# A streaming encoder trunk: who scales the rows of the norms, and what TensorE does between rows

## What was changed

GpSimd scales rows 4, 5 and 8 to 13 of Y in norms 1 to 3. TensorE multiplies row 0 for tiles 2 and 3 before it waits for row 1, and row 1 for them before it waits for row 4. The product over the sum of squares comes behind chunk seven counted from zero, the eighth, where it came behind the seventh, in norms 1 to 3. In the down projection the splits of chunks 8 and 9 no longer stand behind the reciprocal root of the pre norm, and the swap product comes one chunk later.

```diff
@@ -286,6 +286,8 @@
         def last_chunk(phase, i, t):
             return Chunk(phase, i, tile_chunks(phase, i, t)[-1]).number + 1
 
+        BETWEEN = {1: 0, 4: 1}
+
         def gemm_first(pe, phase, s):
 
 
@@ -303,15 +305,24 @@
                     continue
                 pe.wait_ge(evacuated, tile_number(phase, 0, ch.tile) - 3)
                 pe.wait_ge(lo_done, ch.number + 1)
+            between = {} if phase == IN else BETWEEN
             for kk in range(HEAD if phase == IN else 0, a0.units):
+                if kk in between:
+                    for ch in (Chunk(phase, 0, 2), Chunk(phase, 0, 3)):
+                        if between[kk] == 0:
+                            pe.wait_ge(evacuated, tile_number(phase, 0, ch.tile) - 3)
+                            pe.wait_ge(lo_done, ch.number + 1)
+                        at = between[kk]
+                        product(pe, psum[ch.tile][:, 0:T], ch, at, H_HI[:, at, :], H_LO[:, at, :], at == 0, False)
                 pe.wait_ge(h_ready, KT * s + kk + 1)
                 for ch in (a0, a1):
                     mm = product(pe, psum[ch.tile][:, 0:T], ch, kk, H_HI[:, kk, :], H_LO[:, kk, :], kk == 0, False)
                     if kk == a0.units - 1:
                         mm.then_inc(chunk_done, 1)
             for k in range(2, 8):
-                gemm_chunk(pe, phase, 0, k, H_HI, H_LO, KT, (h_ready, KT * s) if k == 4 else None)
-                if k == (7 if phase == IN else 6):
+                rest = (len(between), UNITS) if k < 4 and between else None
+                gemm_chunk(pe, phase, 0, k, H_HI, H_LO, KT, (h_ready, KT * s) if k == 4 else None, rest)
+                if k == 7:
                     pe.wait_ge(x_summed, SUMS * (s + 1))
                     pe.matmul(psum[STAT][:, 0:T], ones[:], ssx[:], start=True, stop=True).then_inc(n_sum, 1)
 
@@ -1063,6 +1074,8 @@
                 return [(0, 1), (1, 1)] + [(k, 2) for k in range(2, KT, 2)]
             return [(0, 4), (8, 2), (4, 4), (10, 2), (12, 2), (14, 2)]
 
+        POOL_ROWS = [4, 5, 8, 9, 10, 11, 12, 13]
+        rows_scaled = sem("rows_scaled")
         BANK_ROWS = KT // 2
         ROW_BANKS = [5, 6, 7, 0, 1, 2, 3, 4]
         rows_added, rows_out = sem("rows_added"), sem("rows_out")
@@ -1072,7 +1085,7 @@
                 pe.matmul(psum[ROW_BANKS[k]][:, 0:T], ident[:], X[:, k, :], start=True, stop=False)
 
         def scaled_rows(pe, rows, scaled):
-            pe.wait_ge(y_scaled, KT * 3 + scaled)
+            pe.wait_ge(y_scaled, (KT - len(POOL_ROWS)) * 3 + scaled)
             for k in rows:
                 pe.matmul(psum[ROW_BANKS[k]][:, 0:T], ident[:], Y[:, k, :], start=False, stop=True).then_inc(rows_added, 1)
 
@@ -1167,6 +1180,12 @@
                 pe.matmul(psum[7].rearrange("p (r c) -> p r c", r=4), one, one.unsqueeze(1).to_broadcast([P, 4, P]),
                           start=True, stop=True)
 
+        def norm_pool(pool, s):
+
+            pool.wait_ge(n_rstd, stat[s, "post"] + 1)
+            for k in POOL_ROWS:
+                pool.tensor_tensor(Y[:, k, :], Y[:, k, :], RSA, ALU.mult).then_inc(rows_scaled, 1)
+
         def norm_dve(dve, s):
             post, pre = stages[s]
             groups = row_groups(s)
@@ -1192,12 +1211,15 @@
                         dve.wait_ge(evacuated, tile_number(phase, TRIPS[phase] - 1, TILES[phase] - 1) + 1)
                     else:
                         dve.wait_ge(y_weighted, KT * (s // 2))
-                dve.tensor_tensor(Y[:, rows, :], Y[:, rows, :], RSA.unsqueeze(1).to_broadcast([P, n, T]), ALU.mult)\
-                    .then_inc(y_scaled, n)
-                done += n
-                if not pre and k0 < BANK_ROWS:
-                    continue
-                dve.wait_ge(y_scaled, KT * (s - 1) + done)
+                if pre and k0 in POOL_ROWS:
+                    dve.wait_ge(rows_scaled, len(POOL_ROWS) * (s - 1) + POOL_ROWS.index(k0 + n - 1) + 1)
+                else:
+                    dve.tensor_tensor(Y[:, rows, :], Y[:, rows, :], RSA.unsqueeze(1).to_broadcast([P, n, T]), ALU.mult)\
+                        .then_inc(y_scaled, n)
+                    done += n
+                    if not pre and k0 < BANK_ROWS:
+                        continue
+                    dve.wait_ge(y_scaled, (KT - len(POOL_ROWS)) * (s - 1) + done)
                 dve.tensor_tensor(X[:, rows, :], X[:, rows, :], Y[:, rows, :], ALU.add).then_inc(x_ready, n)
                 if pre and g > 0:
                     lower(g - 1)
@@ -1437,8 +1459,9 @@
 
         def down_act(act):
             down_splits(act, split_hi, to_split("down", 0, 0))
-            pre_stat_act(act, 2)
             for t in range(4):
+                if t == 2:
+                    pre_stat_act(act, 2)
                 split_hi(act, "down", 0, 8 + t)
                 down_out_act(act, t)
             down_splits(act, split_hi, (12, 13))
@@ -1498,9 +1521,11 @@
             dve.memset(mx[:], 0.0)
             dve.memset(sums[:], 1.0).then_inc(filled, 1)
             square_sum(dve, 2)
+            down_splits(dve, split_lo, (8, 9))
             dve.wait_ge(n_rstd, stat[2, "pre"] + 1)
             for t in range(4):
-                split_lo(dve, "down", 0, 8 + t)
+                if t >= 2:
+                    split_lo(dve, "down", 0, 8 + t)
                 down_out_dve(dve, t)
             down_splits(dve, split_lo, (12, 13))
             down_out_dve(dve, 4)
@@ -1533,7 +1558,7 @@
             gemm_first(pe, "down", 2)
             for k in range(8, len(CHUNKS["down"])):
                 gemm_chunk(pe, "down", 0, k, H_HI, H_LO, KT)
-                if k == 8:
+                if k == 9:
                     pe.wait_ge(y_done, 1)
                     pe.matmul(psum[6][:, 0:T], swap[:], Y[:, 2 * LATENT, :], start=True, stop=True).then_inc(m["swapped_k"], 1)
                 if k == 11:
@@ -1837,6 +1862,7 @@
             for layer in range(2):
                 if layer == 1:
 
+                    norm_pool(pool, 2)
                     pool.wait_ge(x_summed, 3 * SUMS)
                     pool.dma_start(cache, a["cache"]).then_inc(m["cache_in"], 16 * LATENT)
                     for n in range(2):
@@ -1850,6 +1876,7 @@
                     pool.wait_ge(conv_stored, 16)
                 for half in range(2):
                     if half == 0:
+                        norm_pool(pool, 2 * layer + 1)
                         pool.wait_ge(n_rstd, stat[2 * layer + 1, "pre"] + 1)
                     ffn_pool(pool, layer, half, 0)
                     with pool.Fori(1, NI) as i:
```

## The computation

```python
def trunk(x, ...):                      # 288 tokens (256 + 32), D_MODEL 2048, two layers
    for layer in range(2):
        h = rms_norm(x, norm_w[layer, 0])
        m = hgrn2_mixer(h, ...) if layer == 0 else mla_mixer(h, ...)   # mla starts with down = h @ w_down
        x = x + rms_norm(m, norm_w[layer, 1])
        f = conv_ffn(rms_norm(x, norm_w[layer, 2]), ...)               # starts with u = h @ w_in
        x = x + rms_norm(f, norm_w[layer, 3])
```

## Baseline

| what | value |
|---|---|
| time, median of 3 executions | 2686.69 us (2686.28 to 2686.72) |
| span of the profiled execution (its own time was not kept apart from those three) | 2684.1 us |
| TensorE / VectorE / ScalarE / GpSimd busy | 99% / 66% / 49% / 15% |
| TensorE waits for VectorE's h_lo (L1181) | 7.4 us, 10 times, longest 0.9 us |
| TensorE waits for VectorE's sum ssx (L1215) at L316 | 1.0 us, 3 times |
| TensorE's products wait for VectorE's w_lo (L242) | 1.1 us, 2 times |
| chain of waits | TensorE 94%, VectorE 4%, ScalarE 1% |

### Profiler output for the unedited kernel

How to read it: one execution, slowest core, us unless ns; L and a number is a source line. 1 busy time by engine, 2 the same in 40 slices (tenths; PEclk the granted TensorE clock), 3 DMA queues, 4 the chain that set the end, 5 groups by cost and what they waited for, 6 DMA issues and landing times.

```text
span 2684.1 us, 55341 instructions
## 1 busy us (share of the span) xinstructions
PE 2665.3 (99%) x19774; PEld 2642.2 (98%) x19774; DVE 1762.4 (66%) x2908; ACT 1303.7 (49%) x2181; POOL 405.2 (15%) x792
## 2 busy tenths in 40 slices
PE   9999999999999999999999999999999999999999
PEld 9999999999999999999999999999999999999998
DVE  7888888848776534676645865548666535666644
ACT  6565666545444333444444566545444433444443
POOL 2111111101322100222200000002322101222200
PEclk9999999999999999999999999999999999999999
DMA  6444444444545555444555422344545555545553
GB/s 239 141 140 138 143 137 132 138 168 131 176 163 165 162 165 167 164 165 163 163 166 169 141 90 90 118 157 142 172 159 169 162 165 163 170 157 168 162 165 121
DMA packets 123105, 413.60 MB, mean 154 GB/s; under 512 B 13904, under 2 KB 20208, under 8 KB 123024
## 3 DMA queue, kind: packets, MB, share of 16 engines
q1 hardware_dynamic: 114912, 406.37, 47.0%
q10 hardware_dynamic: 7056, 3.21, 0.4%
q0 software_dynamic: 1056, 2.92, 0.3%
HBM read 406.97 MB, written 5.48 MB: 154 GB/s over the span
## 4 chain that ended last, share of the span: by engine, by line
PE 94%; DVE 4%; ACT 1%; issue 1%; DMA 0%; DVEq 0%; ACTq 0%; SPq 0%
PE bank L248 30%; PE bank L250 29%; PE bank L249 29%; DVE w_lo L242 1%; DVE Y L1195 1%; DVE X L1201 1%; DVE h_lo L1181 1%; PE bank L1756 1%; PE bank L828 1%; DVE Y L1215 1%; PE bank L789 0%; PE bank L796 0%; PE bank L829 0%; ACT w_hi L235 0%; PE bank L1761 0%
## 5 line engine op out<-in xcount | busy, mean ns | idle before, releaser
L248 PE MATMUL bank<-h_hi,w_hi 128*128 128x288 f32 (+1 forms) x4208 | 1262.7, 300 | 10.2 <-DVE h_lo L1181 7.4
L242 DVE TENSOR_TENSOR w_lo<-raw,w_hi 128x1024 fp32r<-128x1024 f32 (+1 forms) x784 | 952.3, 1225 | 452.7 <-ACT w_hi L235 452.3
L249 PE MATMUL bank<-h_lo,w_hi 128*128 128x288 f32 (+1 forms) x4208 | 1248.9, 297 | 0.0
L250 PE MATMUL bank<-h_hi,w_lo 128*128 128x288 f32 (+1 forms) x4208 | 1245.5, 296 | 0.0
L235 ACT ACTIVATE w_hi<-raw 128x1024 fp32r<-128x1024 f32 (+1 forms) x784 | 805.9, 1037 | 848.2 <-PE bank L250 839.6
L248 PEld LDWEIGHTS bank<-h_hi,w_hi 128*128 128x128 f32 x4208 | 789.5, 188 | 16.6 <-DVE h_lo L1181 9.9
L250 PEld LDWEIGHTS bank<-h_hi,w_lo 128*128 128x128 f32 x4208 | 792.8, 188 | 0.2
L249 PEld LDWEIGHTS bank<-h_lo,w_hi 128*128 128x128 f32 x4208 | 790.9, 188 | 0.6
L1370 POOL TENSOR_TENSOR ext<-yt,small 128x256 f32<-128x256 f32 x176 | 213.2, 1211 | 1502.2 <-ACT yt L1256 1033.9
L248 PE MATMUL bank<-g_hi,w_hi 128*128 128x288 f32 x1408 | 416.8, 296 | 0.0
L249 PE MATMUL bank<-g_lo,w_hi 128*128 128x288 f32 x1408 | 415.4, 295 | 0.0
(11 more groups left out here) (266 smaller groups left out, 2102.2 us busy)
## 6 DMA issues: line engine op xcount, KB each, us to landing
raw<-in_w_fi SPq DMA_DIRECT2D x352, 512.0 KB, 4.0
raw<-in_w_hi_in SPq DMA_DIRECT2D x128, 512.0 KB, 4.0
raw<-in_w_fo SPq DMA_DIRECT2D x128, 512.0 KB, 3.5
raw<-in_w_fo SPq DMA_DIRECT2D x64, 384.0 KB, 3.4
raw<-in_w_ho SPq DMA_DIRECT2D x32, 512.0 KB, 4.1
raw<-in_w_mo SPq DMA_DIRECT2D x32, 512.0 KB, 3.9
raw<-in_w_down SPq DMA_DIRECT2D x18, 512.0 KB, 4.4
raw<-in_w_ukv SPq DMA_DIRECT2D x16, 512.0 KB, 3.7
```

The costliest lines, as they stand in the source:

```text
L242: dve.tensor_tensor(lo, raw[:, ch.slot, 0:ch.units * P], hi.bitcast(F32), ALU.subtract).then_inc(lo_done, 1)
L248: pe.matmul(out, top[:, w], rhs_hi, start=start, stop=False)
L249: pe.matmul(out, top[:, w], rhs_lo, start=False, stop=False)
L250: return pe.matmul(out, rest[:, w], rhs_hi, start=False, stop=stop)
```

## On the chip

The edit hardly moved the run time (+0.39%).

The changed kernel takes 2697.41 us (median of 5, 2695.79 to 2698.06) against 2686.46 us before: 1.0039 times as long, with a 95% interval of 1.0028 to 1.005. The profiled execution took 2696.23 us, its span is 2694.4 us, 10.3 us more than the span of before. The busy shares hardly differ.

What follows compares the result with a forecast made beforehand. TensorE, 99% busy, was taken to bound the kernel. Gaps filled in three norms (8.4 us), slow products avoided (1 us) and sum and down splits moved (about 1 us) made 10.4 us: 2676.3 us, range 2671.5 to 2682.0 us.

Steps and rivals of the forecast that it cites:

- moving the sum saves time: Sum of squares and down splits, waited for 1.5 us in all: moving them was to save about 1 us.
- whether GpSimd would keep up: In the norms, GpSimd's eight scaled rows at 1.2 us each were to take 10 us and arrive in time.
- 2.7 us faster in each norm: VectorE loses four scalings counted at 0.68 us each, bringing a pair of rows every 1.65 us instead of 2.39.
- The way to slower that the prediction did name: Engines hinder each other, GpSimd rows take 3 us, TensorE waits before row 12: about 2700 us; slower had chance 0.04.
- that spread: GpSimd's multiply of 256 columns, 1.07 us median and 1.84 us at most, used to judge whether its rows come in time.
- third step: TensorE's gaps after rows shrink from 3.5 to about 0.7 us: 2.8 us a norm, 8.4 us in all.
- later rows and splits stay ahead of TensorE: In each norm, later rows and splits were to cause no wait, since VectorE ends its chain 2.7 us earlier.
- A clock drop avoided in norm 2: Before the down projection, fourteen products 0.24 us apart were to speed up in part once gaps are filled: 1 us.

## Review

### Why the prediction was wrong

It said 2676.3 us, 10 us faster; the kernel takes 2697.41 us, 11 us slower. Norms 1 and 3 are those ahead of the two FFNs, norm 2 is the one ahead of the down projection; the sum of squares is the one that VectorE makes in each norm (ssx) and TensorE adds up over the partitions with one product.

**The main cause: the sum of squares one chunk later.** With that product one chunk later in norms 1 and 3 and nothing else changed, the kernel before rose from 2686.4 to 2693.6 us; with it put back there in the changed kernel, 8.0 of the 11 us were gone (2697.4 to 2689.4 us). The prediction had it saving, with the down splits, 1 us, because TensorE's 0.3 us waits for ssx would go. They did go. But the product over the sum of squares also starts a chain: reciprocal root, scaled outputs, convolution, and, behind the convolution in VectorE's program, the split of the weights' fourth chunk in the second trip (a trip is one round over four tiles of outputs). That chain is 13.0 us long and TensorE had 13.4 us of other work for it. The slack was 0.4 us and the move took 3.2 us, so TensorE now stands 2.7 us in each FFN. In layer 1's FFN, where the clock stayed up behind that pause, 3.0 us are lost; in layer 0's, where about a dozen products behind it ran at the low clock (0.44 us for 0.29, granted clock 0.69 from 662 to 666 us), 4.3 us. The step that failed is that moving the sum saves time: what waits for the moved product was never followed to its end, and it waits 13 us behind the place of the edit.

**The second cause: GpSimd holds up VectorE.** The prediction asked only whether GpSimd would keep up. It did, at 1.01 us a row where 1.2 us was taken. VectorE was taken to be 2.7 us faster in each norm, four scalings at 0.68 us. Instead, in the 8.3 us in which both work, each of its operations lasted 0.4 to 0.6 us longer (0.45 us became 1.05 us), 4.2 us in sum. The scalings saved even more than forecast, 0.86 us each and 3.4 us a norm, but not enough; with a wait of 0.60 us for ScalarE, which the faster rows now left without a pause, VectorE's chain in norm 1 ended 1.5 us later. The hold falls on the first rows, just where TensorE has nothing else: it stood 2.75 us for row 0. So the step that failed here is a cost put at nothing, what GpSimd's work does to VectorE's. Eight GpSimd multiplies on tiles that nobody else used, added to the kernel before, had the same effect on VectorE and cost 13.0 us, 4.3 us a norm; with VectorE scaling all rows again, the changed kernel took 4.7 us less. The way to slower that the prediction did name, both engines hindering each other, had the right kind of trouble at the wrong engine and row: GpSimd three times slower and late at row 12, against VectorE slowed to half its speed at row 0. Its 2700 us lies near the 2697 us measured, but by chance: it had no part for the FFNs, which lost most. The sign stood in the kernel before: GpSimd's multiply of 256 columns took 0.74 us alone and up to 1.84 us, and VectorE's g_lo of 288 columns 1.00 us for 0.45 when it started beside one. The prediction took that spread for GpSimd's own.

The Trainium skill, in "SBUF — State Buffer", section "Who interferes with whom", says that a VectorE instruction with two inputs in SBUF contends with a GpSimd instruction that reads SBUF, since its second input comes through a read interface which the two share. The traces agree: every VectorE operation stretched in the norms has two such inputs (0.45 to 1.05 us), and it made no difference whose tiles GpSimd read. That the shared interface is the reason was not tested by itself, with one input or with a GpSimd operation that reads nothing. The section gives no price; by its rule alone the prediction's 2.7 us a norm was open to doubt ahead of the run. It also calls the shared ports an exclusive lock. The traces fit that: the operation under way keeps its duration and the other waits (GpSimd's multiply behind VectorE's split 1.07 us for 0.74, VectorE's g_lo behind GpSimd 1.00 us for 0.45).

**The gaps.** The prediction's third step was that 3.5 us of gaps a norm would shrink to 0.7 us and stay gained. With VectorE scaling all rows and the product back in place, what is left of the change being rows 0 and 1 taken early for two more tiles and the down projection's part, two of the gaps were indeed filled, yet norms 1 and 3 took 35.7 and 36.1 us, as before to the tenth. TensorE came earlier to the last rows and in norm 1 waited 0.9 us for h_lo there and 0.36 us for ssx. The norm ends when VectorE's chain ends: already in the kernel before TensorE waited 0.3 to 0.4 us for ssx at the end of each norm. So work put forward on TensorE is idled away later. The prediction held that later rows and splits stay ahead of TensorE, because VectorE ends its chain 2.7 us earlier; that end was the very thing that did not come earlier.

**What was right.** A clock drop avoided in norm 2 was put at 1 us, and the down splits, together with the moved sum, at 1 us; with both harmful parts out the stretch of norm 2, down projection and attention was 1.1 us shorter and free of the low clock, and the whole kernel 2685.3 us against 2686.5 us, a difference within the interval of its ratio (0.9986 to 1.0005). How much of that is the clock stays open. In the changed kernel as a whole the mean granted clock was lower, not higher: 0.996 to 0.998 against 0.999 to 1.000. GpSimd was in time with its rows, as forecast, with margin.

### What to carry to other kernels

Before a producer is moved later to spare its engine a short wait, follow its result through every engine's program order to the next thing that engine needs, and compare that chain with the work that covers it; here a 0.3 us wait was exchanged for one of 2.7 us, 13 us further on. Operations of one kind whose durations spread from 0.74 to 1.84 us in a trace are worth a look at what ran beside them, before more of them are added. Work given to GpSimd is not free for VectorE while both read SBUF: price it by what VectorE's operations last beside GpSimd, and place it where VectorE is not what TensorE waits for (such a place was not tried here). A gap filled on the engine that is waited upon is worth something only if what ends the stretch also ends earlier.

### What the runs showed of the hardware

- Beside a GpSimd multiply of 128x288 f32, VectorE's multiplies of that size lasted 1.05 us for 0.45, its h_lo 1.04 for 0.51, and its multiplies of 128x576 1.35 for 0.75; the effect was there only while GpSimd worked and did not depend on the tiles.
- The two took turns rather than slowing each other evenly. In the kernel before, GpSimd's multiply of 256 columns that started beside VectorE's split ended 0.60 us after the split (0.74 us alone), and VectorE's g_lo that started beside that multiply ended 0.32 us after it (0.45 us alone): the one behind outlasts the other by 0.13 to 0.14 us less than its own duration alone. Turns of this kind would make a round of one GpSimd multiply of 288 columns (an estimate from 0.74 us for 256 and 0.25 us for 32: 0.81 us) and one VectorE multiply (0.45 us) last about 1.0 us. In the first 4 us of norm 1 VectorE started one operation about every 1.0 us, and GpSimd finished one every 1.04 us.
- Behind pauses of 2.7 us TensorE's products lasted 0.44 us instead of 0.29 in norm 1 and in layer 0's FFN, but not in layer 1's FFN of the same execution, where the product that ended a wait of 2.72 us was back to 0.40 us with normal ones behind it. Which pause costs the clock differed from run to run: 3.0 to 4.5 us were lost in an FFN with the same 2.7 us wait.
